# Prompt attention scores as three float32r products of high and low parts, in a fused decoder-layer kernel on eight cores

## The chip, the cores and the metric

One Trainium2 chip, all 8 of its cores. Each core runs the same program on its own eighth of the work, with no exchange between cores. The time is that of the slowest core, in device microseconds (us). The engines of a core are called TensorE (PE: matmuls, PEld: its weight loads), VectorE (DVE), ScalarE (ACT), GpSimd (POOL) and SyncE (SP, which issues the DMAs).

## The reference, cut to what matters

One layer for a prompt of 1024 tokens and 8 sample streams of 8 tokens, all in float32; of it, what the change touches:

```python
z = _rms_norm(x, attn_norm_g) @ w_in                  # q | k | v | a | gate
q = _rms_norm(q.reshape(N, T, 8, 64), q_norm_g)       # per head
k = _rms_norm(k.reshape(N, T, 8, 64), k_norm_g)
s = einsum(q, k) * 64 ** -0.5                         # prompt: (128,1), (512,4), (2048,16) windows
attn = softmax-combined patterns @ v                  # sample: against 1024 cached keys + its own
u = a * sigmoid(gate); c = silu(layer_norm(causal_depthwise_conv31(u)))
x = x + concat(attn, c) @ w_out
x = x + (silu(h @ w_gate) * (h @ w_up)) @ w_down      # h = rms_norm(x), D_FF = 2816
```

The new keys and values are outputs too.

## The kernel before, in words

A core owns 128 prompt tokens and one sample stream of 8 tokens (`NTOK` = 136). With the earlier prompt tokens that its queries and its convolution look at it has `NCOL` = 712 columns, cut into six tiles (`TILES`: five of 128 tokens and, as tile 4, one of 72 that ends with the 8 sample tokens; the last tile, 5, holds the 128 own tokens). The heads go in four pairs (`NPAIR`): of a pair, one head lies in partitions 0 to 63, the other in 64 to 127.

All weights come as pieces of 128 x 1024 float32 (0.5 MB) in one stream of 94, in order: 8 for a and gate, 4 for q, 4 for v, 4 for k, 8 of w_out (`N_O` = 20), 44 of w_gate and w_up (`N_F` = 28), 22 of w_down. The pieces of a, gate, v and k land in `raw`, six places of 4 KB per partition (`RAWS`), and are cut by ScalarE (`high`, line 832) and VectorE (`low`, line 1066) into a float32r high part and a low part. From there on pieces stay whole (float32): first into the six raw places, then into the twelve half places of `ring` (`WHOLE`, so `NWHOLE` = 18). SyncE's queue issues them in order in `whole_piece`, each when the piece that held its place before is used up (`w_used`, `lo_done`); between them it issues the copies of the old cache, the cached values (`cvv`), the residual `y` and the outputs.

TensorE runs one order written out by hand: a and gate; queries; for each key tile t `keys(t)` and, two tiles later, `turn_keys` (transposes, line 612, into PSUM bank t % 2); values tile by tile; `sample_scores` (line 631, into banks 0 and 1) between two halves of `vals(3)`; then `scores(1)` to `scores(4)` (line 642, one for each pair of heads, into banks 0 to 3) among values, transposes of probabilities (line 666) and products with the values (line 699); then w_out and the feed-forward part (line 502).

Around the keys: ScalarE squares a key tile (`key_squares`), VectorE sums and scales (`key_meansq`), ScalarE takes the root, VectorE norms the tile (`key_norm`, line 1239, straight from PSUM), TensorE turns it, and ScalarE copies the turned tile times the gain `kgc` from PSUM to `kT` (`take_keys`, line 973, two tiles later; the last two after all its other work of the stage). In between VectorE does the taps of two convolution channel groups (`taps`, line 1167), ScalarE and GpSimd those of the other two. When all its taps are done, VectorE sums the convolution over channels (line 1284) and goes on to the masked minima of the scores (`mask_min`, line 1294), each of which TensorE's next scores wait for (`d_tt`). The queries are normed on VectorE into `qT` at t = 0 and 1.

The scores before:

```python
for c0, c1 in ((0, 512), (512, NCOL)):
    for hh in range(2):
        r = slice(DH * hh, DH * hh + DH)
        last = pe.matmul(ps[:, 1024 * hh + c0:1024 * hh + c1], qT[r, n - 1, TS:NTOK],
                         kT[r, n - 1, c0:c1], start=True, stop=True)
```

Of the kernel before, what the change touches and what calls it, by code (L numbers as in the profile page):

```python
# [5 lines left out]
F32 = mybir.dt.float32  # L6
F32R = mybir.dt.float32r
# [87 lines left out]
WHOLE = [("raw", (len(SPLIT) + i) % RAWS) for i in range(RAWS)]  # L95
# [12 lines left out]
def layer(nc, w_stream, xT, small_d, mats_d, stT, mask_p, mask_s, kT_c, v_c, cache_k, cache_v,  # L108
          yT_out, ko, vo, uo, so, nk_old, nv_old):
    with ExitStack() as ctx:  # L110
# [18 lines left out]
        def sem(name):  # L129
            return ctx.enter_context(nc.semaphore(name))  # L130
# [30 lines left out]
        xq = place("xq", [P, 2, NCOL])  # L161
        raw = place("raw", [P, RAWS, PC])
# [34 lines left out]
        kT = place("kT", [P, NPAIR, NCOL])  # L197
# [8 lines left out]
        lr = place("lr", [P, NTOK])  # L206
# [12 lines left out]
        def bank(b, n=512, off=0):  # L219
# [18 lines left out]
        k_mm, k_sq, k_ss, k_ms, k_rt, k_rs, k_n, k_tr, k_ev = (sem(f"k_{n}") for n in (  # L238
            "mm", "squares", "square_sums", "meansq", "root", "rstd", "normed", "turned", "out"))
# [113 lines left out]
        def _(sp):  # L353
# [7 lines left out]
            def whole_piece(n):  # L361

                i = n - N_O
                if i < 0:
                    sp.wait_ge(w_used, 3 + (n - N_Q) // 2)
                elif i < RAWS:
                    sp.wait_ge(*lo_done(SPLIT[len(SPLIT) + i - RAWS]))
                elif i < RAWS + 4:
                    sp.wait_ge(w_used, used_after(N_K + 3))
                elif i < NWHOLE:  # L370
                    sp.wait_ge(w_used, used_after(N_V + 3))
                else:
                    sp.wait_ge(w_used, n - NWHOLE + 1)
                sp.dma_start(whole_slot(n), w_stream[n]).then_inc(whole_landed(n)[0], 16)
# [39 lines left out]
            for n in range(20, 26):  # L414
                whole_piece(n)
# [5 lines left out]
            for n in range(26, 30):  # L421
                whole_piece(n)
# [3 lines left out]
            for n in range(30, 38):  # L426
                whole_piece(n)

            sp.wait_ge(k_ev, NT)
            sp.dma_start(ko.rearrange("a p n -> p a n"), kT[:, :, S_AT:NCOL]).then_inc(s_out, 16)  # L430
# [7 lines left out]
            for n in range(38, N_PIECES):  # L438
                whole_piece(n)
# [53 lines left out]
        def _(pe):  # L493
# [112 lines left out]
            def turn_keys(t):  # L606
                w = TILES[t][1]
                pe.wait_ge(k_n, t + 1)
                if t >= 2:
                    pe.wait_ge(k_ev, t - 1)  # L610
                for p in range(NPAIR):
                    last = pe.transpose(bank(t % 2, w, p * w), kn[0:w, t % 2, p * P:(p + 1) * P], ident[0:w, 0:w])  # L612
                last.then_inc(k_tr, 1)
# [10 lines left out]
            def sample_scores():  # L624
                pe.wait_ge(q_b, 2)
                pe.wait_ge(k_ev, NT)
                pe.wait_ge(ck_in, 16)
                for c0, c1 in ((0, 512), (512, CK), (CK, SK)):
                    for p in range(NPAIR):
                        keys_ = ckT[:, p, c0:c1] if c0 < CK else kT[:, p, S_AT:OWN]  # L630
                        last = pe.matmul(ps[32 * p:32 * p + 32, c0:c1], qb[:, p, :], keys_, start=True, stop=True)  # L631
                last.then_inc(d_s, 1)

            def scores(n):

                if n == 1:
                    pe.wait_ge(q_m, 2)
                pe.wait_ge(d_tt, 2 * n - 1 if n > 1 else 1)
# [180 lines left out]
        def _(act):  # L819
# [150 lines left out]
            def take_keys(t):  # L970
                t0, w = TILES[t]
                act.wait_ge(k_tr, t + 1)
                act.activation(kT[:, :, t0:t0 + w], bank(t % 2, NPAIR * w).rearrange("p (a n) -> p a n", n=w), ACT.Copy,
                               scale=kgc).then_inc(k_ev, 1)

            for t in range(NT):
                key_squares(t)
                if t >= 2:
                    take_keys(t - 2)
                prods(4)  # L980
                key_root(t)
                if t == 0:
                    act.wait_ge(q_m, 2)
                    act.activation(qm[:], qm[:], ACT.Sqrt).then_inc(q_rt, 1)
                prods(5)

# [75 lines left out]
        def _(dve):  # L1062
# [449 lines left out]
```

## Time and profile before

| what | us |
|---|---|
| median of three runs | 283.52 (282.38 to 304.28) |
| the profiled execution | 283.05 |
| its span, slowest core (3) | 281.3 |
| spans of the eight cores | 279.4 to 281.3 |
| TensorE busy | 275.5 |
| VectorE busy | 125.6 |
| ScalarE busy | 110.6 |

A busy share is an average over stages. What sets the end is read from the chain of waits and, within a stage, from what each engine waits for. The profiled execution's own time is 1.75 us more than its slowest core's span.

### The profile page before, as it was taken

What the parts mean: (1) busy time and instruction counts of PE and PEld (TensorE: products, weight loads), DVE (VectorE), ACT (ScalarE), POOL (GpSimd) and SP (SyncE); (2) the same over time, 40 slices, a digit from 0 to 9 for tenths busy, and PEclk for the clock granted to TensorE, in tenths of its full rate; (3) what the DMA queues carried; (4) which work ended last, traced back from release to release, by engine and by line L of the source; (5) the groups of instructions that cost most, each with busy time, mean ns of one, the idle gap of its engine ahead of it and who ended that gap; (6) DMA issues with size and microseconds to landing.
All of it is one profiled execution on the core that took longest, in us unless ns stands there. A gap on an engine that the chain in (4) does not pass through costs nothing.

```text
span 281.3 us, 5231 instructions; the slowest of 8 cores (279.4 to 281.3 us)
## 1 busy us (share of the span) xinstructions
PE 275.5 (98%) x2082; PEld 252.7 (90%) x2082; DVE 125.6 (45%) x287; ACT 110.6 (39%) x240; POOL 45.7 (16%) x91
## 2 busy tenths in 40 slices
PE   8699999999999999999999999999999999999996
PEld 8599999888886876687899999999999999999996
DVE  1388978789999983658403141111111111000000
ACT  3578996496579543795605330000000000000000
POOL 0000021058478910000000021111101111000000
PEclk9989999999999999999999999999999999999999
DMA  6999998999998097006997999999999999950000
GB/s 148 279 309 307 310 323 266 256 317 344 158 158 157 17 250 260 0 0 141 307 319 122 289 311 317 337 333 319 319 281 290 283 277 285 278 187 20 12 10 20
DMA packets 22615, 62.70 MB, mean 223 GB/s; under 512 B 4152, under 2 KB 9016, under 8 KB 22464
## 3 DMA queue, kind: packets, MB, share of 16 engines
q1 hardware_dynamic: 22592, 62.38, 77.3%
q8 instruction: 16, 0.26, 0.4%
q14 instruction: 7, 0.06, 0.1%
HBM read 61.13 MB, written 5.44 MB: 237 GB/s over the span
## 4 chain that ended last, share of the span: by engine, by line
PE 94%; DMA 3%; SPq 1%; ACT 0%; issue 0%; DVE 0%
PE ps L502 52%; PE ps L589 8%; PE ps L591 8%; PE ps L590 8%; DMA raw<-in_w_stream 3%; PE ps L530 2%; PE ps L497 2%; PE ps L498 2%; PE ps L499 2%; PE ps L699 2%; PE ps L666 2%; PE ps L642 2%; PE ps L612 1%; PE ps L678 1%; PE ps L631 1%; PE ps L562 0%
## 5 line engine op out<-in xcount | busy, mean ns | idle before, releaser
L502 PE MATMUL ps<-h,whole 128*128 128x136 f32 x512 | 60.0, 279 | 0.0
L502 PEld LDWEIGHTS ps<-h,whole 128*128 128x128 f32 x512 | 59.6, 190 | 0.0
L1054 ACT ACTIVATE sl<-gt 128x136 f32<-128x136 f32 x22 | 7.0, 316 | 65.9 <-DVE gt L1381 65.8
L487 POOL TENSOR_TENSOR s<-sl,r 128x136 f32<-128x136 f32 x22 | 10.4, 472 | 127.9 <-ACT sl L1054 127.9
L589 PE MATMUL ps<-ring,x 128*128 128x512 f32 (+1 forms) x72 | 28.9, 402 | 0.0
L591 PE MATMUL ps<-ring,x 128*128 128x512 f32 (+1 forms) x72 | 28.5, 396 | 0.0
L590 PE MATMUL ps<-ring,x 128*128 128x512 f32 (+1 forms) x72 | 28.4, 395 | 0.0
L502 PE MATMUL ps<-acts,whole 128*128 128x136 f32 x224 | 26.3, 279 | 0.0
L502 PEld LDWEIGHTS ps<-acts,whole 128*128 128x128 f32 x224 | 26.1, 190 | 0.0
L502 PE MATMUL ps<-h,raw 128*128 128x136 f32 x192 | 22.6, 279 | 0.0
L502 PEld LDWEIGHTS ps<-h,raw 128*128 128x128 f32 x192 | 22.4, 190 | 0.0
L1384 DVE TENSOR_TENSOR acts<-ps,s 128x136 f32<-128x136 f32 x22 | 6.6, 300 | 32.5 <-PE ps L502 29.5
L465 POOL TENSOR_TENSOR cv<-cv,prod 128x128 f32<-128x128 f32 x30 | 17.3, 576 | 19.1 <-ACT prod L942 19.1
L1066 DVE TENSOR_TENSOR ring<-raw,ring 128x1024 fp32r<-128x1024 f32 x14 | 17.3, 1241 | 5.6 <-ACT ring L832 5.4
L1381 DVE TENSOR_TENSOR gt<-ps,r 128x136 f32<-128x136 f32 x22 | 6.6, 299 | 29.1 <-PE ps L502 29.0
L1387 DVE TENSOR_TENSOR y<-ps,y 128x136 f32<-128x136 f32 x8 | 2.4, 299 | 38.4 <-PE ps L502 38.4
L942 ACT ACTIVATE prod<-u,small 128x128 f32<-128x128 f32 x58 | 18.4, 390 | 0.0
L832 ACT ACTIVATE ring<-raw 128x1024 fp32r<-128x1024 f32 x14 | 14.7, 1053 | 4.9 <-DMA raw<-in_w_stream 4.9
L465 POOL TENSOR_TENSOR cvo<-cvo,prod 128x128 f32<-128x128 f32 x28 | 15.6, 558 | 5.1 <-ACT prod L942 5.1
L591 PEld LDWEIGHTS ps<-ring,x 128*128 128x128 f32 (+1 forms) x72 | 13.0, 180 | 3.8
L590 PEld LDWEIGHTS ps<-ring,x 128*128 128x128 f32 (+1 forms) x72 | 13.0, 180 | 3.6
L589 PEld LDWEIGHTS ps<-ring,x 128*128 128x128 f32 (+1 forms) x72 | 13.0, 180 | 3.5
(174 smaller groups left out, 459.8 us busy)
## 6 DMA issues: line engine op xcount, KB each, us to landing
whole<-in_w_stream SPq DMA_DIRECT2D x52, 512.0 KB, 9.4
raw<-in_w_stream SPq DMA_DIRECT2D x42, 512.0 KB, 8.6
out_nk_old<-in_cache_k SPq DMA_DIRECT2D x4, 512.0 KB, 16.2
out_nv_old<-in_cache_v SPq DMA_DIRECT2D x4, 512.0 KB, 18.9
xr<-in_xT SPq DMA_DIRECT2D x4, 418.0 KB, 14.0
ckT<-in_kT_c SPq DMA_DIRECT2D x1, 1536.0 KB, 11.7
cvv<-in_v_c SPq DMA_DIRECT2D x1, 1536.0 KB, 11.1
xr<-in_xT SPq DMA_DIRECT2D x4, 294.0 KB, 8.4
```

The costliest lines, as they stand in the source:

```text
L465: pool.tensor_tensor(dst, dst, prod[:, i % PRODS, :], ALU.add).then_inc(cp_a, 1)
L487: pool.tensor_tensor(s2[:, f % 2, :], sl[:, f % 2, :], r2[:], ALU.mult).then_inc(g_s2, 1)
L502: return pe.matmul(bank(b, NTOK), whole_slot(n)[:, k * P:(k + 1) * P], x, start=first, stop=last)
L589: pe.matmul(out[0:w], h, wh, start=(k == 0), stop=False)
L590: pe.matmul(out[0:w], h, wl, start=False, stop=False)
L591: last = pe.matmul(out[0:w], l, wh, start=False, stop=(k == KT - 1))
L832: act.activation(cut_piece(n)[:, 0, :], raw[:, raw_slot(n), :], ACT.Copy).then_inc(w_hi, 1)
L942: act.activation(dst if j == 1 else prod[:, i % PRODS, :], src, ACT.Copy, scale=w).then_inc(cp_p, 1)
L1054: act.activation(sl[:, f % 2, :], gt[:, f % 2, :], ACT.Silu).then_inc(g_si, 1)
L1066: dve.tensor_tensor(w[:, 1, :], raw[:, raw_slot(n), :], w[:, 0, :].bitcast(F32), ALU.subtract).then_inc(w_lo, 1)
L1381: dve.tensor_tensor(gt[:, i, :], bank(gate_bank(f), NTOK), r2[:], ALU.mult).then_inc(g_t, 1)
L1384: dve.tensor_tensor(acts[:, f, :], bank(up_bank(f), NTOK), s2[:, i, :], ALU.mult).then_inc(g_av, 1)
```

## The change

The keys and the prompt queries are kept as two float32r tensors each: a high part (the float32 value written as float32r) and a low part (the value less its high part). The scores of a pair are summed in PSUM from three products: high queries with high keys, high queries with low keys, low queries with high keys. The low parts of the keys, the two parts of the queries and `lr` (before among the small tensors) lie in places 2 to 5 of `raw`, so whole pieces use only places 0 and 1 there (`NRAW` = 2, `NWHOLE` = 14), and the calls in SyncE's queue are shifted by four pieces. The sample scores and the key output use a whole copy `kf` of the 136 own columns. ScalarE writes `kf`, the high keys and the high queries; VectorE the low parts: `key_low(t - 2)` behind `key_norm(t)`, the low queries behind the last `key_norm`, and the low parts of tiles 4 and 5 behind all taps.

```diff
-WHOLE = [("raw", (len(SPLIT) + i) % RAWS) for i in range(RAWS)]
+NRAW = 2
+WHOLE = [("raw", i) for i in range(NRAW)]
...
+        kTl = place("kTl", [P, NPAIR, NCOL], F32R, at + NRAW * PC * 4)
+        qh, ql = (place(name, [P, NPAIR, NQ], F32R, at + NRAW * PC * 4 + 4 * NPAIR * (NCOL + i * NQ))
+                  for i, name in enumerate(("qh", "ql")))
+        lr = place("lr", [P, NTOK], F32, at + NRAW * PC * 4 + 4 * NPAIR * (NCOL + 2 * NQ))
...
-        kT = place("kT", [P, NPAIR, NCOL])
+        kTh = place("kTh", [P, NPAIR, NCOL], F32R)
...
+        kf = place("kf", [P, NPAIR, NTOK])
...
-                elif i < RAWS:
-                    sp.wait_ge(*lo_done(SPLIT[len(SPLIT) + i - RAWS]))
-                elif i < RAWS + 4:
+                elif i < NRAW:
+                    sp.wait_ge(*lo_done(SPLIT[2 * RAWS + i]))
+                elif i < NRAW + 4:
...
             def sample_scores():
                 pe.wait_ge(q_b, 2)
+                pe.wait_ge(k_f, 2)
                 pe.wait_ge(k_ev, NT)
+                pe.wait_ge(k_lo, NT)
...
-                    for hh in range(2):
-                        r = slice(DH * hh, DH * hh + DH)
-                        last = pe.matmul(ps[:, 1024 * hh + c0:1024 * hh + c1], qT[r, n - 1, TS:NTOK],
-                                         kT[r, n - 1, c0:c1], start=True, stop=True)
+                    for i, (q, k) in enumerate(((qh, kTh), (qh, kTl), (ql, kTh))):
+                        for hh in range(2):
+                            r = slice(DH * hh, DH * hh + DH)
+                            last = pe.matmul(ps[:, 1024 * hh + c0:1024 * hh + c1], q[r, n - 1, :],
+                                             k[r, n - 1, c0:c1], start=(i == 0), stop=(i == 2))
...
+                if t == S_TILE:
+                    act.activation(kf[:, :, 0:TS], turned_keys[:, :, S_ROW:S_ROW + TS], ACT.Copy, scale=kgc).then_inc(k_f, 1)
+                elif t == NT - 1:
+                    act.activation(kf[:, :, TS:NTOK], turned_keys, ACT.Copy, scale=kgc).then_inc(k_f, 1)
+                act.activation(kTh[:, :, t0:t0 + w], turned_keys, ACT.Copy, scale=kgc).then_inc(k_ev, 1)
...
+            def key_low(t):
+                t0, w = TILES[t]
+                dve.wait_ge(k_ev, t + 1)
+                dve.scalar_tensor_tensor(out=kTl[:, :, t0:t0 + w], in0=bank(t % 2, NPAIR * w).rearrange("p (a n) -> p a n", n=w),
+                                         scalar=kgc, in1=kTh[:, :, t0:t0 + w].bitcast(F32), op0=ALU.mult,
+                                         op1=ALU.subtract).then_inc(k_lo, 1)
+
+            def query_low():
+                dve.wait_ge(q_hi, 1)
+                dve.tensor_tensor(ql[:], qT[:, :, TS:NTOK], qh[:].bitcast(F32), ALU.subtract).then_inc(q_lo, 1)
...
                 key_norm(t)
+                if t >= 2:
+                    key_low(t - 2)
...
+                else:
+                    query_low()
             taps(DVE_CT * TAPS)
+            key_low(NT - 2)
+            key_low(NT - 1)
```

Left out here: `turn_keys` also waits for the low part of the tile that was in its bank before, `scores(1)` also for both parts of the queries, and `query_high` on ScalarE stands behind the fourth key tile.

## Rows read from the trace of the kernel before

**Rows 1.** The page: busy time by engine (part 1), the chain's shares (part 4)

```profile
PE 275.5 (98%) x2082; PEld 252.7 (90%) x2082; DVE 125.6 (45%) x287; ACT 110.6 (39%) x240; POOL 45.7 (16%) x91
...
PE 94%; DMA 3%; SPq 1%; ACT 0%; issue 0%; DVE 0%
```

**Rows 2.** The cores: span and mean granted TensorE clock

```profile
core 3: 281.3 us, clock 0.994
...
core 5: 280.5 us, clock 1.000
```

**Rows 3.** Waits of TensorE: line, releaser: us in total, times, longest

```profile
PE ps L530 <- ACT x L836: 1.2, 1, 1.2
...
PE ps L530 <- ACT ring L832: 0.9, 1, 0.9
```

**Rows 4.** Windows, core 3: length, busy time (count) by engine, PEclk, DMA, GB/s

```profile
13.00:14.00 1.00, 0.80 (x3) 0.80 (x4) 0.39 (x1) 1.00 (x4) 0.00 (x0) 0.60 0.94 284
14.00:15.00 1.00, 1.00 (x6) 1.00 (x5) 1.00 (x3) 0.88 (x3) 0.00 (x0) 0.50 1.04 336
...
16.00:17.00 1.00, 1.00 (x7) 1.00 (x6) 0.99 (x3) 0.55 (x1) 0.00 (x0) 0.69 0.96 307
```

**Rows 5.** The chain that ended last, in order of time: start, us, what

```profile
105.02 1.47 PE ps L631 x22
...
130.99 1.40 PE ps L642 x8
...
162.13 116.77 PE ps L502 x1008
```

**Rows 6.** Timeline of the first prompt scores: matmuls (PE), weight loads (PEld)

```profile
109.41 1.47 PE L642 MATMUL ps<-kT,qT 64*128 64x512 f32 x8
...
109.41 0.30 PEld L642 LDWEIGHTS ps<-kT,qT 64*128 64x128 f32 x4 [0.36 <-issue]
109.94 0.19 PEld L642 LDWEIGHTS ps<-kT,qT 64*128 64x128 f32 x2 [0.24 <-issue]
```

**Rows 7.** Timeline of TensorE: float32r matmuls, ten apart, then 52 apart

```profile
102.28 0.39 PE L590 MATMUL ps<-ring,x 128*128 128x512 f32 x1
...
104.62 0.40 PE L591 MATMUL ps<-ring,x 128*128 128x512 f32 x1
...
19.87 0.29 PE L498 MATMUL ps<-x,ring 128*128 128x294 f32 x1
...
26.92 0.30 PE L499 MATMUL ps<-x,ring 128*128 128x294 f32 x1
```

**Rows 8.** Timeline of VectorE; in brackets its idle time before and releaser

```profile
36.35 2.35 DVE L1071 SCALAR_TENSOR_TENSOR x<-xr,small,x 128x418 fp32r<-128x418 f32 x4 [1.40 <-ACT x L840]
...
96.16 0.69 DVE L1224 TENSOR_REDUCE cols<-ksq 128x8 f32<-128x512 f32 x1 [0.39 <-ACT ksq L962]
...
103.45 1.18 DVE L1284 TENSOR_REDUCE lr<-cv 128x136 f32<-128x544 f32 x1
106.58 0.97 DVE L1294 CUSTOM_DVE_ANT_0 probs_s<-ps,mks 128x776 f32<-128x776 f32 x1 [1.95 <-PE ps L631]
...
128.61 0.89 DVE L1294 CUSTOM_DVE_ANT_0 probs<-ps,mkp 128x712 f32<-128x712 f32 x1
```

**Rows 9.** Lines of VectorE by form: count, busy us, mean ns, idle before

```profile
L1066 DVE TENSOR_TENSOR ring<-raw,ring 128x1024 fp32r<-128x1024 f32 x14 | 17.3, 1241 | 5.6 <-ACT ring L832 5.4
...
L1071 DVE SCALAR_TENSOR_TENSOR x<-xr,small,x 128x418 fp32r<-128x418 f32 x8 | 4.9, 650 | 1.4 <-ACT x L840 1.4
...
L1071 DVE SCALAR_TENSOR_TENSOR x<-xr,small,x 128x294 fp32r<-128x294 f32 x8 | 3.8, 520 | 5.9 <-ACT x L836 5.9
```

**Rows 10.** Timeline of ScalarE: the last two turned key tiles

```profile
101.81 1.13 ACT L973 ACTIVATE kT<-ps,small 128x288 f32<-128x288 f32 x2 [4.20 <-PE ps L612]
```

**Rows 11.** Waits of SyncE's queue, and DMA issues (count, KB, us to landing)

```profile
SPq L374 <- PE ps L502: 81.3, 54, 3.4
...
whole<-in_w_stream SPq DMA_DIRECT2D x52, 512.0 KB, 9.4
```

More of the change, by code:

```diff
@@ L161, in layer @@
         xq = place("xq", [P, 2, NCOL])
+        kTl = place("kTl", [P, NPAIR, NCOL], F32R, at + NRAW * PC * 4)
+        qh, ql = (place(name, [P, NPAIR, NQ], F32R, at + NRAW * PC * 4 + 4 * NPAIR * (NCOL + i * NQ))
+                  for i, name in enumerate(("qh", "ql")))
+        lr = place("lr", [P, NTOK], F32, at + NRAW * PC * 4 + 4 * NPAIR * (NCOL + 2 * NQ))
+        assert NRAW * PC + NPAIR * (NCOL + 2 * NQ) + NTOK <= RAWS * PC
         raw = place("raw", [P, RAWS, PC])
@@ L205, in layer @@
         cols = place("cols", [P, 96])
-        lr = place("lr", [P, NTOK])
+        kf = place("kf", [P, NPAIR, NTOK])
         g1s, g2s, qgs, kgc = small[:, 0:8], small[:, 8:16], small[:, 16:17], small[:, 17:18]
@@ L237, in layer @@
             "gain", "taken", "squares", "square_sums", "meansq", "root", "rstd", "normed", "b_zeroed", "b_filled"))
-        k_mm, k_sq, k_ss, k_ms, k_rt, k_rs, k_n, k_tr, k_ev = (sem(f"k_{n}") for n in (
-            "mm", "squares", "square_sums", "meansq", "root", "rstd", "normed", "turned", "out"))
+        k_mm, k_sq, k_ss, k_ms, k_rt, k_rs, k_n, k_tr, k_ev, k_lo, k_f = (sem(f"k_{n}") for n in (
+            "mm", "squares", "square_sums", "meansq", "root", "rstd", "normed", "turned", "hi", "lo", "whole"))
+        q_hi, q_lo = sem("q_hi"), sem("q_lo")
         v_mm, v_ev = sem("v_mm"), sem("v_out")
@@ L413, in _ @@
             sp.dma_start(ckT[:], kT_c.rearrange("a p c -> p a c")).then_inc(ck_in, 16)
-            for n in range(20, 26):
+            for n in range(20, 22):
                 whole_piece(n)
@@ L420, in _ @@
             sp.dma_start(cvv[:], v_c.rearrange("a p c -> p a c")).then_inc(cv_in, 16)
-            for n in range(26, 30):
+            for n in range(22, 26):
                 whole_piece(n)
@@ L425, in _ @@
             sp.dma_start(y[:], xT[:, :, S_AT:NCOL].rearrange("k p n -> p k n")).then_inc(y_in, 16)
-            for n in range(30, 38):
+            for n in range(26, 34):
                 whole_piece(n)
-            sp.wait_ge(k_ev, NT)
-            sp.dma_start(ko.rearrange("a p n -> p a n"), kT[:, :, S_AT:NCOL]).then_inc(s_out, 16)
+            sp.wait_ge(k_f, 2)
+            sp.dma_start(ko.rearrange("a p n -> p a n"), kf[:]).then_inc(s_out, 16)
             sp.wait_ge(v_ev, NT)
@@ L437, in _ @@
             sp.dma_start(so, ust[:, :, TS:SW]).then_inc(s_out, 16)
-            for n in range(38, N_PIECES):
+            for n in range(34, N_PIECES):
                 whole_piece(n)
@@ L610, in turn_keys @@
                     pe.wait_ge(k_ev, t - 1)
+                    pe.wait_ge(k_lo, t - 1)
                 for p in range(NPAIR):
@@ L629, in sample_scores @@
                     for p in range(NPAIR):
-                        keys_ = ckT[:, p, c0:c1] if c0 < CK else kT[:, p, S_AT:OWN]
+                        keys_ = ckT[:, p, c0:c1] if c0 < CK else kf[:, p, 0:TS]
                         last = pe.matmul(ps[32 * p:32 * p + 32, c0:c1], qb[:, p, :], keys_, start=True, stop=True)
@@ L637, in scores @@
                     pe.wait_ge(q_m, 2)
+                    pe.wait_ge(q_hi, 1)
+                    pe.wait_ge(q_lo, 1)
                 pe.wait_ge(d_tt, 2 * n - 1 if n > 1 else 1)
                 for c0, c1 in ((0, 512), (512, NCOL)):
-                    for hh in range(2):
-                        r = slice(DH * hh, DH * hh + DH)
-                        last = pe.matmul(ps[:, 1024 * hh + c0:1024 * hh + c1], qT[r, n - 1, TS:NTOK],
-                                         kT[r, n - 1, c0:c1], start=True, stop=True)
+                    for i, (q, k) in enumerate(((qh, kTh), (qh, kTl), (ql, kTh))):
[3 more added lines that the diff above has]
+                                             k[r, n - 1, c0:c1], start=(i == 0), stop=(i == 2))
                 last.then_inc(d_s, 1)
@@ L972, in take_keys, with query_high @@
                 act.wait_ge(k_tr, t + 1)
-                act.activation(kT[:, :, t0:t0 + w], bank(t % 2, NPAIR * w).rearrange("p (a n) -> p a n", n=w), ACT.Copy,
-                               scale=kgc).then_inc(k_ev, 1)
+                turned_keys = bank(t % 2, NPAIR * w).rearrange("p (a n) -> p a n", n=w)
+                if t == S_TILE:
[3 more added lines that the diff above has]
+                act.activation(kTh[:, :, t0:t0 + w], turned_keys, ACT.Copy, scale=kgc).then_inc(k_ev, 1)
+            def query_high():
+                act.wait_ge(q_t, 2)
+                act.activation(qh[:], qT[:, :, TS:NTOK], ACT.Copy).then_inc(q_hi, 1)
             for t in range(NT):
@@ L985, in _ @@
                 prods(5)
+                if t == 3:
+                    query_high()
             def exps(m):
```

## The prediction

> **What bounds the kernel now.** I began with the shares of the page. TensorE is busy 98% of the 281.3 us and makes up 94% of the chain that ended last [rows 1]. So only two things change the time: what TensorE's own instructions cost, and any moment at which it has nothing to run. The waits of TensorE are few: before its weights come it stopped for late input, the two longest times for 1.2 and 0.9 us, both before 13.2 us [rows 3]. From there on every other engine is ahead of it. The second view is the windows around those stops. The granted clock is at half (0.5, 1.2 GHz instead of 2.4) from 13.4 to 16.7 us, right behind the two stops, and then whole again to the end [rows 4]. In full-speed time this lost 0.4 + 0.5 + 0.5 + 0.3 = 1.7 us. The row of 15 to 16 us is as that of 14 to 15. Core 3, which had this fall, is the slowest; core 5 kept its clock, has a mean of 1.000 and ends 0.8 us earlier [rows 2]. A stop therefore has two prices: its length, and a fall of the clock behind it.
>
> Third, the chain in order of time, at the change. The sample scores start at 105.02, and a pair's prompt scores take 1.40 us on the chain (the row is the fourth pair's; all four read 1.40) [rows 5]. The reader should see that the whole of what the change can save sits in 4 x 1.40 = 5.6 us, 2% of the span. Fourth, VectorE: through the key stage it has a single gap, 0.39 us at 96.16. It starts the channel sums of the convolution at 103.45, as its last work before the sample scores, and then waits 1.95 us for TensorE [rows 8]. VectorE is thus not the bound, but it has about 2 us of room there and no more. ScalarE has room: it waits 4.20 us for the last turned keys [rows 10].
>
> **The scores themselves.** Before, each of a pair's four products (two heads, 512 and 200 columns) goes through the array in two passes of about two cycles a column. In rows: 1008 passes of 136 columns in 116.77 us are 0.116 us each [rows 5], and 136 x 2 / 2.4 GHz is 0.113. The two heads lie in different halves of the rows and run side by side: eight passes take 1.47 us from first to last [rows 6], where one after another they would need 2 x 2 x 712 x 2 / 2.4 = 2.37 us. After, each product is three float32r matmuls. A float32r matmul of 512 columns takes (104.62 - 102.28) / 10 = 0.234 us, one of 294 columns (26.92 - 19.87) / 52 = 0.136 us [rows 7]. No float32r row has 200 columns or a half of the rows. For 200 columns the lower bound is the stream, 200 x 0.234 / 512 = 0.09, and the upper one the 294-column row, 0.136. Each matmul loads its own 128 columns of queries; the second pair of loads begins 0.11 us behind the first (four loads of 0.19 in 0.30 us) [rows 6], so I take 0.11. A pair then takes 0.11 for its first load + 3 x 0.234 + 3 x 0.11 = 1.14 us, 0.26 less than 1.40. Four pairs: **-1.05 us** (bounds -1.6 with nothing but streams and -0.7 with 0.136).
>
> Are the twelve loads hidden? In the trace the second pair of loads runs while the first matmul, in the same half of the rows, is under way (loads end at 109.71, the next matmuls' loads start at 109.94) [rows 6]. The Trainium skill ("TensorE: Matmul & The Clock Gate", what overlaps and what doesn't) says that a weight load overlaps a running matmul only when its row group differs, which speaks against a change that trebles the loads. By that rule the products of one head would each wait for their load, and the saving would turn into a loss; the rows say otherwise, and I sum by the rows (the rule's case is among the rivals).
>
> **The new work ahead of the scores.** VectorE gets six low parts of keys and one of queries. The sample scores now wait for all six (their output lies in the two banks from which the low parts are read), and VectorE does the last two only behind all taps of the convolution. A low part of keys is a two-step operation with a scalar from memory over 512 elements (288 for tile 4). The nearest rows are the low parts of x: 0.520 us for 294 elements and 0.650 for 418 [rows 9], 1.05 ns an element; four of 418 in 2.35 us start 0.567 apart [rows 8]. So 512 elements take 0.567 + 94 x 0.00105 = 0.67, and 288 take 0.567 - 130 x 0.00105 = 0.43. The low part of the queries is a plain subtraction of 512, half of the 1.241 us for 1024 [rows 9]: 0.62. Sum: 5 x 0.67 + 0.43 + 0.62 = 4.4 us. The one gap takes up 0.39, so what started at 103.45 starts at 107.45, and the last low part is written by 107.5. TensorE stands from 105.02 to 107.5: **+2.5 us**. Bounds: every low part at the plain subtraction's price gives 5 x 0.62 + 0.35 + 0.62 - 0.39 = 3.7 and a stop of 2.2. With no overlap between one operation and the next (0.75 and 0.51 of busy time) it is 5 x 0.75 + 0.51 + 0.62 - 0.39 = 4.5 and a stop of 3.0. Behind the stop are the sample scores, the second half of the values of tile 3, and the first prompt scores. VectorE meanwhile does the channel sums (1.2 us), done before the sample scores end, so this costs nothing more.
>
> Earlier in the stage, turning key tile 5 also needs the low part of tile 3. That would be ready about 0.1 us late for it; the later stop takes this in.
>
> ScalarE gets a whole copy of the own keys (8 and 128 columns of 4 pairs) and the queries' high part, some 1.5 us in all. The last of it comes in the 4.20 us in which it waited [rows 10], and VectorE reaches the last low parts only at 106.4. Nothing.
>
> Later waits of TensorE see scores 0.26 us shorter each. The tightest that I find: the fourth scores start at 130.99 and need VectorE's masked minimum of the third, which starts at 128.61 and takes 0.9 [rows 5, 8]. That leaves 1.4 us, and the time between holds no other scores. Nothing.
>
> **The ring of weights.** Places 2 to 5 of the raw ring no longer hold weights, so 14 pieces instead of 18 stand ready. SyncE's queue still issues each as soon as its place is free: it waited 81.3 us, 54 times, for TensorE to free one, and a piece landed 9.4 us (median) after its issue [rows 11]. A piece lasts TensorE 8 matmuls of two passes, 16 x 0.116 = 1.85 us, so a place freed 13 pieces ahead gives 24 us for 9.4. The copies of the old cache move ahead by four pieces in the same queue; nothing on the chain waits for them. Nothing, and if that cover were gone it would be four pieces of 1.85 us.
>
> **The clock.** A stop of 2.5 us in one piece is longer than all that stood ahead of the fall at 13.4 us (1.2 + 0.9 in 4 us, with some work between) [rows 3, 4]. I take it that the clock falls on most cores: 1.7 us each. The slowest core of now already has one such fall. If it has a second, it is +1.7; if another core (0.8 us lower) leads, +0.9. I take **+1.3**.
>
> **Sum.** The profiled execution took 283.05 us around a span of 281.3; the runs shown have a median of 283.52 with one far above, and 282.4 to 283.5 else, so 283.05 is a fair start. 283.05 - 1.05 + 2.5 + 1.3 = **285.8 us**.
>
> **Rivals.** (a) *The clock holds.* For it: core 5, with the same program and the same start, kept its clock [rows 2]. 283.05 - 1.05 + 2.5 = 284.5. Chance 0.25. (b) *Narrow float32r matmuls cost as much as float32.* No row is under 294 columns. With 200 columns at two passes of 0.167 each, a pair takes 0.11 + 3 x 0.234 + 3 x 0.333 = 1.81, +1.6 in all instead of -1.05: 288.4. Against it: the per-column price is the same at 512 and 294. Chance 0.12. (c) *The low parts come in time*, because VectorE's added work is shorter or fills gaps that the trace's waits don't show: 283.05 - 1.05 = 282.0. Against it: one gap of 0.39 in that stage. Chance 0.08. (d) *Loads are not hidden.* Three 0.234, three 0.09 and six loads of 0.11 are 1.63 a pair, +0.9 instead of -1.05: 287.8. This is the rule of the Trainium skill above; the rows speak against it. Chance 0.05. (e) On the other side, *the short ring starves TensorE* in the feed-forward part: four pieces fewer are ready, 4 x 1.85 = 7.4 us at most, on top of the stop and the saving: 283.05 + 1.45 + 7.4 = 291.9, slower. It decides from the point where a piece takes over 24 us from issue to landing. Against it: 9.4 us now. Chance 0.03. (f) *The heads run one after the other* in float32r: (3 x 0.234 + 3 x 0.11) x 2 + 0.11 = 2.17 a pair, +3.1: 289.9. Chance 0.04. The forecast keeps 0.43.
>
> A measurement of this kernel tells about 2% from no change, that is under 277.4 or over 288.7 us from 283.05. Slower: (e), (f) and a third of (b), whose bounds reach past that: 0.11. Faster: none of the cases, 0.01. Same: 0.88. The forecast's own range is 284.5 to 287.5. The range for 8 in 10 takes in (a), down to its lower bound with a stop of 2.2 and scores of -1.6 (283.6, rounded to 283.4), and (b), up to 288.6. It leaves out (c), (e) and (f).
>
> **What would show it.** The profile after should have TensorE waiting once near 105 us for VectorE's last low part, 2.2 to 3.0 us; on VectorE, seven new groups of 0.4 to 0.75 us; each pair's scores 1.0 to 1.25 us on the chain with twelve matmuls, heads starting together; the clock at 0.5 for some us behind the stop; no wait of TensorE behind 145 us. The prediction falls if there is no stop at 105 us, if a pair's scores take 1.4 us or more, or if TensorE waits for a landing.

## The result, and the profile after

The changed kernel takes 287.06 us (median of six runs, 285.92 to 325.9); runs in which a whole die of the chip ran at a lower clock, of either kernel, are left out of the ratio. The ratio to the kernel before is **1.0141, 95% interval [1.0119, 1.0163]**: about 4.0 us slower, where the forecast was 2.75. The profiled execution took 286.54 around a span of 284.5 (core 1). The time lies in the predicted range, but the loss is larger than the forecast and well clear of the noise.

The page of the changed kernel, busy time and shares of the chain (to set beside [rows 1]):

```profile
PE 275.9 (97%) x2098; PEld 254.1 (89%) x2098; DVE 128.6 (45%) x294; ACT 111.8 (39%) x243; POOL 43.0 (15%) x91
...
PE 73%; DVE 16%; issue 4%; ACT 3%; DMA 3%; SPq 0%; ACTq 0%; DVEq 0%
```

TensorE's busy time is what it was (275.5), but it is only 73% of the chain, and VectorE, 0% before, has 16%. The cores (span, mean granted clock, [rows 2]), and the waits of TensorE from 70 us on, where the kernel before has none [rows 3]:

```profile
core 0: 282.7 us, clock 0.988
core 1: 284.5 us, clock 0.988
core 2: 281.8 us, clock 1.000
...
core 7: 282.9 us, clock 0.994
```

```profile
PE ps L641 <- DVE kTl L1293: 2.1, 1, 2.1
PE ps L620 <- DVE kTl L1293: 0.4, 1, 0.4
```

The sample scores (L641) wait 2.1 us for VectorE's last low part, and the turning of key tile 5 (L620) 0.4 us for an earlier one. The timeline of VectorE shows why (the counterpart of [rows 8]):

```profile
100.64 0.74 DVE L1293 SCALAR_TENSOR_TENSOR kTl<-ps,small,kTh 128x512 fp32r<-128x512 f32 x1
101.30 0.68 DVE L1299 TENSOR_TENSOR ql<-qT,qh 128x512 fp32r<-128x512 f32 x1
101.90 0.34 DVE L1190 SCALAR_TENSOR_TENSOR cv<-u,small,cv 128x128 f32<-128x128 f32 x1
...
105.43 0.29 DVE L1195 TENSOR_TENSOR cv<-cv,cvo 128x128 f32<-128x128 f32 x1
105.64 1.17 DVE L1293 SCALAR_TENSOR_TENSOR kTl<-ps,small,kTh 128x288 fp32r<-128x288 f32 x2
106.73 1.06 DVE L1324 TENSOR_REDUCE lr<-cv 128x136 f32<-128x544 f32 x1
109.92 0.97 DVE L1334 CUSTOM_DVE_ANT_0 probs_s<-ps,mks 128x776 f32<-128x776 f32 x1 [2.13 <-PE ps L641]
```

VectorE works without a pause. The taps (L1190) run from 101.90 to 105.4, the two last low parts only behind them, and TensorE starts at 107.10 instead of 104.96. What the stop does to the clock stands in the windows of core 1 (columns as in [rows 4]):

```profile
104.00:106.00 2.00, 0.96 (x5) 0.43 (x3) 1.97 (x8) 1.33 (x2) 0.00 (x0) 1.00 0.89 256
106.00:108.00 2.00, 0.90 (x8) 0.38 (x12) 1.79 (x3) 0.00 (x0) 0.00 (x0) 0.81 0.96 365
108.00:110.00 2.00, 2.00 (x25) 1.08 (x17) 0.08 (x1) 0.00 (x0) 0.00 (x0) 0.50 0.73 299
110.00:112.00 2.00, 2.00 (x8) 1.65 (x9) 0.90 (x3) 1.04 (x2) 0.00 (x0) 0.84 0.17 68
```

The granted clock is whole while TensorE stands, and at half (1.2 GHz instead of 2.4) from just behind its restart to about 110.6. The chain of core 1 holds the stop and the scores (start, us, what; [rows 5]):

```profile
106.07 0.75 DVE kTl L1293
106.82 0.28 issue
107.10 2.78 PE ps L641 x20
...
113.23 1.20 PE ps L655 x12
...
121.38 1.21 PE ps L655 x12
```

A pair's scores take 1.20 instead of 1.40, but the sample scores 2.78 instead of 1.47, at half the clock. By stage, from the starts of TensorE's matmuls on all eight cores (us):

| stage | before | after |
|---|---|---|
| keys and first values, up to the sample scores | 45.3 to 45.8, mean 45.59 | 46.9 to 48.6, mean 48.06 |
| sample scores to the first prompt scores | 4.46 | 4.46 on five cores, 5.98 to 6.07 on cores 0, 1, 7 |
| first prompt scores to the end of the fourth | 22.95 | 22.16 |
| from there to w_out | 7.20 | 7.20, on core 1 7.52 |
| w_out to TensorE's end | 139.31 | 139.31 |
| mean of the eight spans | 280.29 | 282.74 |

So the cores lose 2.5 us in the mean ahead of the sample scores, and each gains 0.79 in the scores. The wait at the sample scores itself is 2.06 to 2.14 on seven cores and 1.48 on core 6; the rest of the 2.5 is lost earlier in the stage. Three of eight lose another 1.5 to 1.6 to the clock, and one of these three, core 1, sets the time.

### The profile page after: what moved, and what is told of

Same layout as the page of the kernel before. It is cut to its first block, busy times and chain, and to the rows that moved or that the text cites. A ratio compares the mean times of both kernels' runs of the same rounds, so it can differ in the third digit from the quotient of the medians.

```text
span 284.5 us, 5275 instructions; the slowest of 8 cores (281.5 to 284.5 us)
## 1 busy us (share of the span) xinstructions
PE 275.9 (97%) x2098; PEld 254.1 (89%) x2098; DVE 128.6 (45%) x294; ACT 111.8 (39%) x243; POOL 43.0 (15%) x91
## 4 chain that ended last, share of the span: by engine, by line
PE 73%; DVE 16%; issue 4%; ACT 3%; DMA 3%; SPq 0%; ACTq 0%; DVEq 0%
PE ps L509 50%; DVE cv L1190 3%; PE ps L537 3%; DVE cvo L1190 3%; DMA raw<-in_w_stream 3%; PE ps L504 2%; PE ps L505 2%; PE ps L506 2%; PE ps L712 2%; PE ps L679 2%; PE ps L596 2%; ACT ring L845 2%; PE ps L655 2%; PE ps L597 2%; PE ps L598 2%
## 5 line engine op out<-in xcount | busy, mean ns | idle before, releaser
L509 PE MATMUL ps<-h,whole 128*128 128x136 f32 x608 | 71.2, 279 | 0.0
L509 PEld LDWEIGHTS ps<-h,whole 128*128 128x128 f32 x608 | 70.8, 190 | 0.0
L509 PE MATMUL ps<-acts,whole 128*128 128x136 f32 x288 | 33.9, 279 | 0.0
L509 PEld LDWEIGHTS ps<-acts,whole 128*128 128x128 f32 x288 | 33.6, 190 | 0.0
L472 POOL TENSOR_TENSOR cv<-cv,prod 128x128 f32<-128x128 f32 x30 | 16.1, 536 | 20.9 <-ACT prod L955 20.9
L504 PE MATMUL ps<-x,ring 128*128 128x294 f32 x48 | 14.3, 299 | 0.0
L505 PE MATMUL ps<-x,ring 128*128 128x294 f32 x48 | 14.3, 298 | 0.0
```

The lines of the kernel that those rows point to most:

```text
L472: pool.tensor_tensor(dst, dst, prod[:, i % PRODS, :], ALU.add).then_inc(cp_a, 1)
L504: pe.matmul(out, wh, x[:, 0], start=first, stop=False)
L505: pe.matmul(out, wh, x[:, 1], start=False, stop=False)
L509: return pe.matmul(bank(b, NTOK), whole_slot(n)[:, k * P:(k + 1) * P], x, start=first, stop=last)
```

## The experiments

The table compares each run with the kernel before on the same chip (means over the runs that the ratio takes, us). The time of a run follows its slowest core; the mean of the eight spans shows what an average core gained or lost.

| run | ratio, 95% interval | mean span | slowest span |
|---|---|---|---|
| e7_after_again: the change, second measurement | 1.0122 [1.0105, 1.0139] | +2.54 | +3.11 |
| e1_ring14 | 1.0004 [0.9988, 1.0020] | +0.06 | +0.11 |
| e2_high_only | 1.0000 [0.9976, 1.0023] | -0.50 | -0.08 |
| e3_lows_f32_scores | 1.0137 [1.0115, 1.0158] | +3.46 | +3.99 |
| e4_fill | 1.0051 [1.0033, 1.0068] | +1.85 | +1.58 |
| e8b_lows_twice | 1.0202 [1.0186, 1.0217] | +4.80 | +5.64 |
| e5_lows_first | 1.0014 [0.9990, 1.0039] | -0.10 | +0.36 |
| e6_vals_first | 1.0075 [1.0055, 1.0095] | +1.46 | +1.90 |
| e9_pool_query_low | 1.0025 [1.0002, 1.0047] | +0.20 | +0.42 |
| e10_norms_first | 1.0020 [1.0000, 1.0041] | +0.30 | +0.34 |
| e11_min_before_taps | 1.0002 [0.9982, 1.0022] | -0.46 | -0.05 |
| e12_shift | 0.9970 [0.9954, 0.9986] | -0.75 | -0.97 |
| e13_before_shift | 1.0014 [0.9999, 1.0029] | +0.06 | +0.17 |

The theory: the loss is the stop of TensorE for the low parts that VectorE does behind its taps, and the clock's fall behind the stop. The rivals: the ring of 14, the three float32r products, or the low parts' work itself, wherever it stands.

**The change again.**

> The changed kernel once more, on the same chip as the others of this call. Both theories: ratio 1.012 to 1.016, key stage 47.7 to 48.6 us up to the sample scores, a fall of the clock behind the stop on three or more cores.

Measured 1.0122. The stop is 2.06 to 2.08 us on all eight cores, and the clock falls on four of them (sample scores to first prompt scores 5.98 to 6.06 there, 4.46 elsewhere).

**The ring alone.** The kernel before, with only the ring of the change.

```diff
-WHOLE = [("raw", (len(SPLIT) + i) % RAWS) for i in range(RAWS)]
+NRAW = 2
+WHOLE = [("raw", i) for i in range(NRAW)]
...
```

> The kernel before with whole pieces in 14 places instead of 18 and SyncE's calls shifted by four pieces, nothing else. Theory (VectorE's low parts stop TensorE, and the clock falls behind the stop): no difference, ratio 1.000 within 0.004, no wait of TensorE behind 20 us. Rival (the shorter ring costs the time): ratio 1.010 or more, TensorE waiting for a landing in the feed-forward part.

Measured 1.0004, with every stage as before. The ring costs nothing.

**No low parts.** No low part is made, and the three products are all high by high, so the scores lack their low parts.

```diff
-for i, (q, k) in enumerate(((qh, kTh), (qh, kTl), (ql, kTh))):
+for i, (q, k) in enumerate(((qh, kTh), (qh, kTh), (qh, kTh))):
...
```

> The changed kernel without any low part: VectorE makes none, the three products are all high queries with high keys (so the scores are wrong), the waits for low parts are gone. Theory: no stop near 105 us, no fall of the clock there; what is left is the scores' saving of 4 x 0.2 = 0.8 us: ratio 0.997, about 282.1 us. Rival (the float32r products, ScalarE's whole copies or the ring cost the time): still 1.010 or more.

Measured 1.0000, without the expected gain of 0.3%. The stop and the fall are gone (keys 45.49, sample to prompt scores 4.46 on all cores), and the scores' stage takes 22.25. So the loss comes from the low parts' work, not from the products. The saving is there in the mean span and not in the slowest. In the profiled execution the slowest core, 7, takes 0.39 us longer than most others over the products with the values; the last experiments take this up.

**Low parts, but float32 scores.** All low parts are made and waited for; the scores are one float32 product of whole queries with high keys.

```diff
-for i, (q, k) in enumerate(((qh, kTh), (qh, kTl), (ql, kTh))):
+for i, (q, k) in enumerate(((qT[:, :, TS:NTOK], kTh),)):
...
```

> The changed kernel with all low parts and their waits, but each pair's scores as before from one float32 product (of the whole queries with the high keys, so the scores are rounded). Theory: stop of 2.5 to 2.7 us and the fall as in the changed kernel, scores at 1.40 a pair: 0.8 us above the changed kernel, ratio about 1.017. Rival (the stop is not what costs): ratio at or under 1.005.

Measured 1.0137: stops of 2.06 to 2.10, falls on four of eight cores, scores 22.96. Stop and fall come without any float32r product. The run was expected slower than this; as a ratio it is no different from the change, though its slowest span is 0.9 further from the kernel before than the change's in e7_after_again, as the scores' 0.8 would make it. The two ran on different chips.

**The stop filled.** Nine float32 matmuls of ones, into a bank that nothing reads then, ahead of the sample scores' wait.

```diff
 def sample_scores():
+    for _ in range(9):
+        pe.matmul(bank(4, P), ones_c[:], ones_c[:], start=True, stop=True)
     pe.wait_ge(q_b, 2)
```

> The changed kernel with nine float32 matmuls of 128 x 128 ones into an unused bank ahead of the sample scores' wait, about 2.0 us of work inside the stop. Theory: the sample scores start at the same time as in the changed kernel, but no core's clock falls behind 100 us, and the distance from the sample scores to the first prompt scores is 4.46 us on every core (6.0 on those that fall): ratio about 1.009, 285.3 us. Rival (the fall has another cause, or none of its price is on the end): falls stay, or the ratio stays at 1.014.

TensorE's timeline there (start, us, what):

```profile
104.30 0.39 PE L598 MATMUL ps<-ring,x 128*128 128x512 f32 x1
104.53 2.17 PE L634 MATMUL ps<-ones_c 128*128 128x128 f32 x18
106.76 1.50 PE L643 MATMUL ps<-ckT,qb 128*32 128x512 f32 x16
```

A window there (columns as in [rows 4]):

```profile
106.00:108.00 2.00, 1.93 (x23) 1.16 (x25) 1.48 (x2) 0.00 (x0) 0.00 (x0) 1.00 0.90 348
```

The sample scores start as late as in the change (keys 47.97 in the mean), but behind them the clock stays whole on all eight cores, and they run at full speed (1.50 in the row). The fall follows from TensorE standing idle, not from the delay. The slowest span is 1.58 over the kernel before, against 3.11 for the change: **the fall costs about 1.5 us of the time**, as much as it costs one core that has it (1.5 to 1.6). The figure is not quite clean. The two ran on different chips, and the nine matmuls also move TensorE's later instructions, which takes away a pause described below. In the profiled execution of e7_after_again that pause (0.47) was on core 3, and not on the slowest core, 6.

**The stop lengthened.** The low parts of tiles 4 and 5 are made twice.

```diff
 key_low(NT - 2)
+dve.wait_ge(k_lo, NT - 1)
+key_low(NT - 2)
+key_low(NT - 1)
+dve.wait_ge(k_lo, NT + 1)
 key_low(NT - 1)
...
```

> The changed kernel with each of the two last low parts written twice, so VectorE reaches the end of them 1.1 to 1.4 us later. Theory: the stop is 3.2 to 3.5 us in one piece instead of 2.1, the clock falls on more cores than in the changed kernel (six or more of eight, against three or four), each fall still costs 1.5 to 1.6 us: ratio 1.017 to 1.020. Rival (the stop is hidden in part): under 1.015.

The wait on its slowest core:

```profile
PE ps L641 <- DVE kTl L1293: 3.4, 1, 3.4
```

1.3 us more of stop took the ratio from 1.0122 to 1.0202, just over what was expected: 2.3 us more (0.0080 x 282). The clock fell on seven of eight cores. The two runs were on different chips.

**The low parts first.** On VectorE the low parts of tiles 4 and 5 go ahead of the taps left, the first masked minimum ahead of the channel sums.

```diff
-taps(DVE_CT * TAPS)
 key_low(NT - 2)
+taps(4)
 key_low(NT - 1)
-dve.tensor_reduce(lr[:], ...)
+taps(DVE_CT * TAPS)
...
```

> The changed kernel with VectorE's order altered: the low parts of tiles 4 and 5 come behind the query's, with four taps between them, ahead of the other nine taps, and the channel sums come behind the first masked minimum. The same work is done. Theory (the stop is the place of the last low parts in VectorE's order): no wait of TensorE over 0.3 us behind 70 us but for the 0.1 to 0.4 at the turning of tile 5, no fall of the clock there; from the key stage's start to the sample scores 45.4 to 46.2 us instead of 48.1, scores 22.2: about 0.5 us under before, ratio 0.996 to 1.001. Rival (VectorE's 4.4 us of added work are lost wherever they stand): ratio 1.010 or more, the wait moved to the channel sums or to the first prompt scores.

Measured 1.0014, just over the upper end of what was expected: no stop, no fall, scores 22.16. The order, not the amount of VectorE's work, makes the loss. What is left over the expected gain: keys 46.16, 0.6 over before, with this wait at about 95 us:

```profile
PE ps L596 <- DVE kn L1262: 0.2, 1, 0.2
```

It is the normed keys of tile 4, pushed back by the low parts ahead of them. From matmul to matmul the wait takes 0.52 on core 0, where 0.03 is usual, so most of the 0.6 stands there. Two cores, one of them the slowest, also took 0.4 to 0.5 longer over the products with the values, which the next run shows more strongly.

**TensorE covers the stop.** The whole of `vals(3)` ahead of the sample scores, half of `vals(4)` behind them.

```diff
-vals(3, range(4))
+vals(3)
 sample_scores()
-vals(3, range(4, KT))
+vals(4, range(4))
...
```

> The changed kernel with TensorE's order altered: both halves of the values of tile 3 ahead of the sample scores, and the first half of those of tile 4 behind them. Theory (TensorE idles for lack of work that it may do): the 2.8 us of values fill the stop, no wait over 0.4 us, no fall; sample scores start 2.5 to 2.8 us later than before but nothing is lost: ratio 0.996 to 1.001, as with VectorE's order altered. Rival: ratio 1.010 or more.

A miss: 1.0075. The stop and the falls are gone, but two other waits opened. Its waits of TensorE, then its chain:

```profile
PE ps L712 <- issue: 1.4, 1, 1.4
...
PE ps L717 <- DVE lr L1367: 0.8, 1, 0.8
```

```profile
133.90 2.33 PE ps L712 x39
136.23 1.35 issue
137.58 0.71 PE ps L712 x9
```

The second layer-norm sum (L717) lost the values that had covered VectorE's work, 0.81 to 0.85 on every core. And in the products with the values (L712) TensorE pauses behind the 39th pass, waiting for no other engine, on four of eight cores, for 0.59 to 1.35.

**The query low part on GpSimd.** As e5_lows_first, with that subtraction moved and three taps moved to the end.

```diff
+pool.wait_ge(q_hi, 1)
+pool.tensor_tensor(ql[:], qT[:, :, TS:NTOK], qh[:].bitcast(F32), ALU.subtract).then_inc(q_lo, 1)
...
```

> The kernel with VectorE's low parts ahead of its last taps, and further the queries' low part on GpSimd behind its taps, and three taps of VectorE moved from behind the fourth key tile to the end. Theory (what was left over before, 0.6 us in the key stage, is TensorE waiting for a norm of keys that stands behind a low part): key stage 45.4 to 45.8 us, scores 22.2 us, no wait of TensorE over 0.1 us there: the 0.8 us of the scores are left, ratio 0.996 to 0.999. Rival (the leftover has another cause, or GpSimd's part makes the first prompt scores wait): ratio 1.000 to 1.004, a wait ahead of the first prompt scores.

A miss: 1.0025. Turning tile 5 now waits 0.31 to 0.74 on seven cores, and on the slowest, core 4, TensorE also pauses in the products with the values (8.21 instead of 7.20 to w_out). VectorE's and GpSimd's timelines:

```profile
97.86 1.04 DVE L1253 TENSOR_SCALAR cols<-cols 128x8 f32<-128x8 f32 x1
```

```profile
97.58 1.29 POOL L488 TENSOR_TENSOR ql<-qT,qh 128x512 fp32r<-128x512 f32 x1
```

An operation on eight elements, 0.23 in the change, takes 1.04 and ends at 98.90, when GpSimd's subtraction ends (98.87); it stands on the way to the normed keys of tile 5, and the low part of tile 3 for which turning tile 5 waits comes behind them. The Trainium skill ("SBUF — State Buffer", two separate sides) states that GpSimd and some forms of VectorE's operations share a pair of ports, which whichever starts first holds for its whole instruction; these rows agree.

**Fewer taps ahead of the norms.** On VectorE two taps at t = 3 and 4 (before five and six), then four, low part 4, five, low part 5, query low part, the other taps, first minimum, channel sums.

> The changed kernel with all of VectorE's work in another order: two taps instead of five and six behind the fourth and fifth key tile, so the norms come earlier; then four taps, the low part of tile 4, five taps, that of tile 5, that of the queries, the other taps, the first masked minimum, the channel sums. Theory (what the earlier order left, 0.6 us in the key stage, is norms and the low part of tile 3 coming late for TensorE): no wait of TensorE over 0.1 us from 70 us to the first prompt scores, key stage 45.3 to 45.9 us, scores 22.2 us, so the 0.75 us of the scores are left: ratio 0.996 to 0.999. Rival (added work on VectorE costs the same 0.6 us wherever it stands): key stage 46.2 us or more, ratio 1.000 or more.

Measured 1.0020, above what was expected. Keys 45.79, but three small waits stand in place of the stop; the two in its row:

```profile
PE ps L717 <- ACT vn L935: 0.4, 1, 0.4
PE ps L641 <- DVE kTl L1293: 0.3, 1, 0.3
```

The first minimum came late, ScalarE's exponentials behind it, and its copy of the values of tile 3 behind those. In the same run VectorE waited 1.67 us for ScalarE ahead of low part 4: room for more taps there.

**The minimum ahead of the last taps.** The edit against e10_norms_first:

```diff
-taps(4)
+taps(10)
 key_low(NT - 2)
-taps(5)
+taps(3)
 key_low(NT - 1)
 query_low()
-taps(DVE_CT * TAPS)
+taps(4)
 mask_min(0)
+taps(DVE_CT * TAPS)
```

> The changed kernel with VectorE's order once more: ten taps ahead of the low part of tile 4 (in the 1.67 us in which VectorE waited there in the run before), three between it and the low part of tile 5 (which can then start at about 102.2 instead of 102.74), then the query low part, four taps, the first masked minimum, the other taps, the channel sums. Theory (the saving of the scores is whole as soon as no engine opens a wait elsewhere): the waits of 0.26 at the sample scores and of 0.37 at the layer-norm sums are gone; the key stage takes 45.4 to 45.8 us as in the kernel before, sample scores to first prompt scores 4.46, the scores' stage 22.16 instead of 22.95; the mean span of the eight cores 0.5 to 0.8 us under that of the kernel before; ratio 0.997 to 0.998. Rival (the time of the slowest of eight hides it): mean span lower by as much, but the slowest core's span within 0.3 us of the kernel before, ratio 0.999 to 1.001, with a pause in the products with the values on one or two cores. Second rival (another wait opens): mean span equal, ratio 1.001 to 1.003, a wait of TensorE of over 0.2 us behind 90 us.

Measured 1.0002: the first rival. Every stage came as planned (keys 45.54, 4.46, 22.16), and the mean span fell by 0.46, the slowest by 0.05. On core 2 the products with the values took 7.66 instead of 7.20: the pause of e6_vals_first, again behind the 39th pass. In this one execution core 2 was not the slowest (279.68, against 279.80 on core 4), so that the pause is what hides the gain is a reading that the next run has to test.

**Where the pause comes from.** Instructions arrive in packets of 16 KB (16 of them on this queue of the page; that they are TensorE's is inferred from what follows):

```profile
q8 instruction: 16, 0.26, 0.4%
```

In the profiled executions of the nine runs with twelve matmuls a pair whose products with the values begin with TensorE's 805th pass, 14 cores of 72 pause there, behind the 39th or 40th of these passes. On these 14 the sixth packet starts when 803 to 824 passes have begun, on the other 58 at 769 to 803, and TensorE goes on 1.2 to 1.6 us after the packet's end. In e4_fill, whose 18 more passes move every later instruction, that packet started at the 697th to 699th pass on all cores, and none paused. So the next run adds 18 passes to e11_min_before_taps, in the idle time at TensorE's start:

```diff
-warm(13)
+warm(9)
+for _ in range(13):
+    pe.matmul(bank(7, P)[0:32, 0:32], ones_c[:, 0:32], ones_c[:, 0:32], start=True, stop=True)
```

> The kernel of the run before (no stop, no fall, all stages as planned, the mean span 0.46 us lower than the kernel before, the slowest core's not) with 18 more passes of TensorE in its opening idle time: four of the 13 opening matmuls of ones are replaced by 13 with 32 columns. Nothing behind the start is changed; every later instruction of TensorE stands 18 passes later in its stream, as it does in the run with nine matmuls of ones ahead of the sample scores. Theory (the pause in the products with the values is TensorE waiting for its own instructions: in the traces so far it comes on exactly those cores on which the sixth packet of instructions starts at the 804th pass or later, and in the run with 18 more passes that packet started at the 698th on every core): the packet starts at about the 698th pass on all cores, no pause on any core, the slowest core about 0.5 us over the mean of the eight instead of 1.1, ratio 0.996 to 0.998. Rival (the pause depends on what the products with the values read, or on the load on the DMA queues alone): pauses on one or two cores, ratio 0.999 to 1.001.

**0.9970 [0.9954, 0.9986]**: it beats both kernels. The packet starts at the 698th or 699th pass on all cores, no core pauses, and the slowest span is 0.97 under the kernel before. Against e11_min_before_taps, on the same chip, the mean time fell by 0.59 us, from 282.07 to 281.48; the rest of the step from 1.0002 is the kernel before, which took 282.03 in the one comparison and 282.40 in the other. Its chain over the same products:

```profile
131.93 2.78 PE ps L714 x48
134.70 1.46 PE ps L681 x12
```

All 48 passes run without a break. The opening itself may have helped a little too: the queries began 0.3 us earlier than in e11_min_before_taps (mean of the cores in one execution each), about as much as that varies. The run that follows alters the opening of the kernel before in the same way and gains nothing, which speaks against the opening as the cause.

The last run asks whether the kernel before would pause at the same place in its stream: 16 more passes in its opening, the scores as they were.

```diff
-warm(13)
+warm(10)
+for _ in range(11):
+    pe.matmul(bank(7, P)[0:32, 0:32], ones_c[:, 0:32], ones_c[:, 0:32], start=True, stop=True)
```

> The kernel before with 16 more passes of TensorE in its opening idle time (three of the 13 opening matmuls of ones replaced by 11 with 32 columns), so that its products with the values stand in the stream of instructions where they stand in the changed kernel, from the 805th pass on. The scores are as before: float32, one product. Theory (place in the stream of instructions): on one to three cores a pause of 0.2 to 1.4 us behind the 39th pass of the products with the values, ratio 1.000 to 1.004. Rival (it takes the twelve float32r matmuls a pair): no such pause on any core, ratio 0.999 to 1.001.

No core paused in the profiled execution (the packet started at the 772nd to 803rd pass), and the ratio is 1.0014 [0.9999, 1.0029]. That settles nothing about the place in the stream: the packets were in time, as on the 58 cores above. It does show that 16 more passes leave the packet's start where it was, while 18 moved it by about a hundred passes; why is open. Whether the pause is more likely with twelve short matmuls a pair stays open too.

## Why the prediction was wrong in size, and where it was right

The mechanism was as forecast: a stop ahead of the sample scores, a fall of the clock behind it, and a saving in the scores too small to pay for them. The size failed: 2.75 us slower was forecast, and about 4.0 was measured. Three terms of the sum were mis-sized, all to the same side: the scores saved 0.79 instead of 1.05, the clock cost the core that sets the time 1.6 instead of 1.3, and "Later waits of TensorE ... Nothing" left out a pause of 0.32 on that core. Together they are 0.9 of the 1.25 us that were missing.

**The stop: right in its cause and its total, not in its split.** The key stage grew by 2.47 in the mean, where the prediction put 2.5. VectorE's prices held: a low part of keys took 0.66 from start to start (0.67 predicted), the query low part 0.60 (0.62). But the wait at the sample scores was 2.06 to 2.14 on seven cores and 1.48 on the eighth, under the 2.2 to 3.0 that the prediction named for it. The rest was lost earlier in the stage, where it saw only 0.1 us. Turning tile 5 waited 0.35 and 0.41 on cores 1 and 2, and on cores 3, 4 and 5 the values of tile 2 waited 0.2 to 0.3 for the normed keys of tile 4. On core 1 the two waits add up to 2.14 + 0.35 = 2.49. On core 0, with no earlier wait, the stop was 2.07 all the same, so the sentence that the later stop takes the earlier wait in is not shown.

**The clock: right in kind, mis-sized.** The term of +1.3 was taken between 0.9 (another core leads) and 1.7 (the slowest has two falls). The clock fell on three or four of eight cores, not on most, and a fall cost a core 1.5 to 1.6. In both profiled executions of the change the slowest core is one with two falls, an early one and the one behind the stop (mean clock 0.988), so the price counts whole: 6.07 instead of 4.46 on core 1.

**The scores: mis-sized.** -0.79 instead of -1.05, because a pair took 1.20, not 1.14. The first pair in the timeline of TensorE after ([rows 6] before):

```profile
113.16 0.50 PE L655 MATMUL ps<-kTh,qh 64*128 64x512 f32 x2
113.50 0.39 PE L655 MATMUL ps<-kTl,qh 64*128 64x512 f32 x2
113.72 0.40 PE L655 MATMUL ps<-kTh,ql 64*128 64x512 f32 x2
113.96 0.26 PE L655 MATMUL ps<-kTh,qh 64*128 64x200 f32 x2
114.05 0.28 PE L655 MATMUL ps<-kTl,qh 64*128 64x200 f32 x2
114.17 0.27 PE L655 MATMUL ps<-kTh,ql 64*128 64x200 f32 x2
114.37 0.50 PE L717 MATMUL ps<-lr,ones_c 128*128 128x136 f32 x2
```

From start to start: 0.34 (the first load's 0.11 with it), 0.22, 0.24, then 0.09 and 0.12 for 200 columns, as predicted. Only the last step, 0.20 to the next matmul over the whole array, is 0.09 longer than the 0.11 that the sum gave it. Why that step is longer is open.

**The sum.** -0.79 + 2.5 + 1.5 = 3.2, against +3.11 in the slowest span and 3.4 by the ratio (0.0122 x 282.3) in the second measurement. The first, four runs against three, gave 4.0. In its profiled execution core 1 also had the pause in the products with the values, 0.32, which no step foresaw: "later waits of TensorE: nothing" held for waits on other engines (none behind 107.1 us), not for its instructions. Between the two profiled executions the difference is 3.49. That the ratio gives 4.0 lies in part in the start: the three executions of the kernel before that it rests on took 282.38, 282.71 and 283.52, two of them under the 283.05 that the prediction called a fair start. What then remains is open.

Two slips in the working change nothing here. Streams alone give 0.97 us a pair, so the bound on the scores is -1.7 and not -1.6; and 0.60 in the row of 13 to 14 us is 0.8 us at half, so the early fall began at 13.2 and not at 13.4.

**The steps put at nothing.** The ring: right (e1_ring14). ScalarE's copies: right; its last high part ends at 103.47, two microseconds ahead of VectorE's need:

```profile
102.79 0.68 ACT L991 ACTIVATE kTh<-ps,small 128x512 fp32r<-128x512 f32 x1
```

**The rivals.** (a), the clock holds: true of most cores, not of the one that sets the time; e4_fill, where it holds on all, gives +1.4 by its ratio (0.0051 x 281.8), this rival's 1.45. (b), (d), (f) fall by the spacings above: 200 columns cost 0.09 to 0.12, the loads don't add up, the two heads share each row. (c) falls by the waits, (e) by e1_ring14. For (d), the weight loads of the same pair:

```profile
113.16 0.19 PEld L655 LDWEIGHTS ps<-kTh,qh 64*128 64x128 f32 x2 [0.36 <-issue]
113.27 0.19 PEld L655 LDWEIGHTS ps<-kTl,qh 64*128 64x128 f32 x2
113.50 0.18 PEld L655 LDWEIGHTS ps<-kTh,ql 64*128 64x128 f32 x2
```

The second product's loads (113.27 to 113.46) run while the first product's matmuls, in the same halves of the rows, hold them until the next start at 113.50, and the matmuls of 512 columns follow each other at 0.22 and 0.24, the 0.234 at which float32r matmuls of 512 columns stand elsewhere. The Trainium skill ("TensorE: Matmul & The Clock Gate", what overlaps and what doesn't) states that a load overlaps a running matmul only when its row group differs; the rows disagree, and the measurement decides.

## What to carry to other kernels

Price added work by where it stands in the order of the engine that feeds the bound engine: the same low parts cost over 3 us behind the taps and next to nothing among them (e11_min_before_taps). A stop costs its length and, where the clock falls behind it, more (here 2.1 and about 1.5 us), and the slowest of several cores pays for both in full. Read the mean span beside the slowest: a saving of a few tenths of a percent that every core has can be eaten on one core by a pause elsewhere, here for TensorE's own instructions.

## What the runs showed of the hardware that I had not expected

- The clock fell behind a stop of 2.1 us on three or four cores of eight, with the same program and nearly the same stop, behind 3.4 us on seven, and on none when the stop was filled with matmuls. On core 2 of e8b_lows_twice the granted clock read 0.50 from 106 to 112 us, and the stage from the sample scores to the first prompt scores took 6.97.
- TensorE can pause up to 1.35 us where a packet of its own instructions arrives late, and a shift of 18 passes in its stream, put into idle time, took the pause away (16 left the packet's start where it was). Why the packet starts some 50 passes later on one core than on another stays open.
- A small operation of VectorE stretched beside GpSimd's work: from 0.23 to 1.04 us beside one subtraction of 128 x 512.
